# Modulation in four column groups, two thirds of it moved inside the first normalisation

## The edit

The 12 chunks are divided. Four (shift and scale of layer 0) stay in the modulation phase, eight are done inside n0, one in each of the tiles 1 to 8. In both places the eight matmuls of a chunk go to four column groups of 32 (the stationary operand is padded from 2 to 32 columns); ACT copies the four partial sums out of PSUM, one more matmul with a selector adds them up, and DVE adds the bias. Bias rows are loaded and result rows stored chunk by chunk, issued by GpSimd. sT is passed from one phase to the next through scratch. The selector is a new constant of two columns.

```diff
+    parts["msel"] = ((p % 32) == f)[:, 0:2]
...
+MOD_FIRST = [(0, n) for n in range(2 * D // HALF)]
+MOD_LATER = [(0, n) for n in range(2 * D // HALF, 3 * D // HALF)] + [(1, n) for n in range(3 * D // HALF)]
+
+
+class ModChunks:
...
+    def load(self, sp, i):
+        l, n = self.steps[i]
+        if i >= 2:
+            sp.wait_ge(self.mm_done, i - 1)
+        sp.dma_start(self.w[:, i % 2], self.A["mod_w"][l, :, n * HALF:(n + 1) * HALF].rearrange("(k p) n -> p k n", p=P)).then_inc(self.w_in[i % 2], 16)
+
+    def side(self, g, i):
+        l, n = self.steps[i]
+        if i >= 2:
+            g.wait_ge(self.row_done, i - 1)
+        for a in range(2):
+            g.dma_start(self.bias[a:a + 1, i % 2], self.A["mod_b"][l:l + 1, n * HALF:(n + 1) * HALF]).then_inc(self.bias_in[i % 2], 16)
+        if i >= 2:
+            self.store(g, i - 2)
+
+    def store(self, sp, i):
+        l, n = self.steps[i]
+        sp.wait_ge(self.row_done, i + 1)
+        sp.dma_start(self.S["mod"][:, l, n * HALF:(n + 1) * HALF], self.rows[:, i % 2]).then_inc(self.stored[i % 2], 16)
...
+    def products(self, pe, i):
+        pe.wait_ge(self.w_in[i % 2], 16 * (i // 2 + 1))
+        if i >= 2:
+            pe.wait_ge(self.part_done, i - 1)
+        for k in range(KD):
+            e = k % 4
+            mm = pe.matmul(self.acc[32 * e:32 * (e + 1), i % 2], self.sT[:, k], self.w[:, i % 2, k], start=(k < 4), stop=(k >= 4), tile_position=(0, 32 * e))
+        mm.then_inc(self.mm_done, 1)
+
+    def total(self, pe, i):
+        pe.wait_ge(self.part_done, i + 1)
+        if i >= 2:
+            pe.wait_ge(self.row_done, i - 1)
+        pe.matmul(self.out[:, i % 2], self.C["msel"], self.part[:, i % 2], start=True, stop=True).then_inc(self.sum_done, 1)
+
+    def parts(self, act, i):
+        act.wait_ge(self.mm_done, i + 1)
+        if i >= 2:
+            act.wait_ge(self.sum_done, i - 1)
+        act.copy(self.part[:, i % 2], self.acc[:, i % 2]).then_inc(self.part_done, 1)
+
+    def add(self, v, i):
+        v.wait_ge(self.bias_in[i % 2], 32 * (i // 2 + 1))
+        if i >= 2:
+            v.wait_ge(self.stored[i % 2], 16 * (i // 2))
+        v.wait_ge(self.sum_done, i + 1)
+        v.tensor_tensor(self.rows[:, i % 2], self.out[:, i % 2], self.bias[:, i % 2], ALU.add).then_inc(self.row_done, 1)
...
-                for a in range(2):
-                    sp.dma_start(bias[a:a + 1, :, :], A["mod_b"][:, :].rearrange("(a l) n -> a l n", a=1)).then_inc(c_in, 16)
-                for i, (l, n) in enumerate(steps):
-                    if i >= 2:
-                        sp.wait_ge(mm_done, i - 1)
-                    sp.dma_start(w[:, i % 2], A["mod_w"][l, :, n * HALF:(n + 1) * HALF].rearrange("(k p) n -> p k n", p=P)).then_inc(w_in[i % 2], 16)
-                sp.wait_ge(row_done, len(steps))
-                sp.dma_start(S["mod"], rows[:, :, :]).then_inc(out_done, 16)
-                sp.wait_ge(out_done, 16)
+                m.load(sp, 0)
+                m.load(sp, 1)
+                for i in range(2, n):
+                    m.load(sp, i)
+                sp.wait_ge(s_ready, 1)
+                sp.dma_start(S["sT"], sT[:, :, :]).then_inc(s_out, 16)
+                sp.wait_ge(s_out, 16)
...
-                    for k in range(KD):
-                        mm = pe.matmul(acc[:, i % 2], sT[:, k, :], w[:, i % 2, k], start=(k == 0), stop=(k == KD - 1))
-                    mm.then_inc(mm_done, 1)
...
+                for i in range(n):
+                    m.products(pe, i)
+                    if i >= 1:
+                        m.total(pe, i - 1)
+                m.total(pe, n - 1)
...
                     sp.dma_start(x[:, i % 2], src).then_inc(x_in[i % 2], 16)
+                    if mod is not None:
+                        if i == 1:
+                            sp.dma_start(sT[:, :, :], S["sT"]).then_inc(sT_in, 16)
+                            m.load(sp, 0)
+                            m.load(sp, 1)
+                        elif 3 <= i <= nm:
+                            m.load(sp, i - 1)
...
+                    if mod is not None and i >= 2:
+                        m.side(g, i - 2)
+                if mod is not None:
+                    m.finish(g)
...
+                    if mod is not None and 2 <= i < nm + 2:
+                        m.parts(act, i - 2)
...
+                    if mod is not None and i >= 3:
+                        m.add(v, i - 3)
                 evict(n - 1)
+                if mod is not None:
+                    m.add(v, nm - 1)
...
                     e.then_inc(turned, 1)
-
+                    if mod is not None and i >= 1:
+                        if i == 1:
+                            pe.wait_ge(sT_in, 16)
+                        if i <= nm:
+                            m.products(pe, i - 1)
+                        if i >= 2:
+                            m.total(pe, i - 2)
```

More of the change, by code:

```diff
@@ L123, in row_bcast, with __init__, finish @@
     return row.rearrange("(a n) -> a n", a=1).to_broadcast([P, row.shape[0]])
-def modulation(nc, A, S):
-    NCH = 3 * D // HALF
+MOD_FIRST = [(0, n) for n in range(2 * D // HALF)]
+MOD_LATER = [(0, n) for n in range(2 * D // HALF, 3 * D // HALF)] + [(1, n) for n in range(3 * D // HALF)]
+class ModChunks:
+    def __init__(self, f, A, C, S, steps, sT):
+        self.A, self.C, self.S, self.steps, self.sT = A, C, S, steps, sT
+        self.w = f.sb("xw", [P, 2, KD, HALF])
+        self.part = f.sb("xpart", [P, 2, HALF])
+        self.rows, self.bias = f.sb("xrows", [2, 2, HALF]), f.sb("xbias", [2, 2, HALF])
+        self.acc, self.out = f.ps("xacc", [P, 2, HALF]), f.ps("xout", [2, 2, HALF])
+        self.w_in, self.bias_in, self.mm_done, self.part_done = f.sem2("xw_in"), f.sem2("xbias_in"), f.sem("xmm_done"), f.sem("xpart_done")
+        self.sum_done, self.row_done, self.stored = f.sem("xsum_done"), f.sem("xrow_done"), f.sem2("xstored")
+    def load(self, sp, i):
[15 more added lines that the diff above has]
+        sp.dma_start(self.S["mod"][:, l, n * HALF:(n + 1) * HALF], self.rows[:, i % 2]).then_inc(self.stored[i % 2], 16)
+    def finish(self, sp):
+        n = len(self.steps)
+        self.store(sp, n - 2)
+        self.store(sp, n - 1)
+        for b in range(2):
+            sp.wait_ge(self.stored[b], 16 * (n // 2))
+    def products(self, pe, i):
[22 more added lines that the diff above has]
+        v.tensor_tensor(self.rows[:, i % 2], self.out[:, i % 2], self.bias[:, i % 2], ALU.add).then_inc(self.row_done, 1)
@@ L129, in modulation @@
+def modulation(nc, A, C, S):
     with Phase(nc, "mod") as f:
@@ L131, in modulation @@
         th = f.sb("th", [P, 2, KD])
[L132 to L139, removed]
+        sT = f.sb("sT", [P, KD, 32])
+        c_in, c_th, v_chain, s_ready, s_out = f.sem("c_in"), f.sem("c_th"), f.sem("v_chain"), f.sem("s_ready"), f.sem("s_out")
+        m = ModChunks(f, A, C, S, MOD_FIRST, sT)
+        n = len(MOD_FIRST)
         with nc.Block() as block:
@@ L145, in _ @@
                     sp.dma_start(cT[:, 1, :], col_view(A["c_ctx"], KD)).then_inc(c_in, 16)
-                for a in range(2):
-                    sp.dma_start(bias[a:a + 1, :, :], A["mod_b"][:, :].rearrange("(a l) n -> a l n", a=1)).then_inc(c_in, 16)
-                for i, (l, n) in enumerate(steps):
-                    if i >= 2:
-                        sp.wait_ge(mm_done, i - 1)
-                    sp.dma_start(w[:, i % 2], A["mod_w"][l, :, n * HALF:(n + 1) * HALF].rearrange("(k p) n -> p k n", p=P)).then_inc(w_in[i % 2], 16)
-                sp.wait_ge(row_done, len(steps))
-                sp.dma_start(S["mod"], rows[:, :, :]).then_inc(out_done, 16)
-                sp.wait_ge(out_done, 16)
+                m.load(sp, 0)
[5 more added lines that the diff above has]
+                sp.wait_ge(s_out, 16)
+            @block.gpsimd
+            def _(g):
+                for i in range(n):
+                    m.side(g, i)
+                m.finish(g)
             @block.scalar
             def _(act):
-                act.wait_ge(c_in, 64)
+                act.wait_ge(c_in, 32)
                 act.activation(th[:, :, :], cT[:, :, :], ACT.Tanh, scale=0.5).then_inc(c_th, 1)
+                for i in range(n):
+                    m.parts(act, i)
             @block.vector
@@ L163, in _ @@
                 ch = Chain(v, v_chain)
+                ch.done(v.memset(sT[:, :, :], 0.0))
                 v.wait_ge(c_th, 1)
                 ch.done(v.scalar_tensor_tensor(out=th[:, :, :], in0=th[:, :, :], scalar=1.0, in1=cT[:, :, :], op0=ALU.add, op1=ALU.mult))
[L167 to L171, removed]
+                v.tensor_scalar(sT[:, :, 0:2].rearrange("p k a -> p a k"), th[:, :, :], 0.5, None, ALU.mult).then_inc(s_ready, 1)
+                for i in range(n):
+                    m.add(v, i)
             @block.tensor
@@ L175, in _, with norm_turn @@
                 pe.wait_ge(s_ready, 1)
[L176 to L179, removed]
-                    for k in range(KD):
```

(20 more changed lines are left out.)

## The program it belongs to

```python
h_lat, h_ctx = x, ctx                                   # (1, 1024, 1024), (1, 256, 1024)
sc, scc = jax.nn.silu(c), jax.nn.silu(c_ctx)            # 1024 channels each
for i in range(DEPTH):                                  # two layers here
    ...
    sh, scl, gt = jnp.split(sc @ mod_w[i] + mod_b[i], 3, axis=-1)      # mod_w[i]: 1024 x 3072, float32
    shc, sclc, gtc = jnp.split(scc @ mod_w[i] + mod_b[i], 3, axis=-1)
    in_lat = rmsnorm(h_lat, norm_w[i]) * (1.0 + scl[:, None]) + sh[:, None]
    in_ctx = rmsnorm(h_ctx, norm_w[i]) * (1.0 + sclc) + shc
    ...
    h_lat = h_lat + gt[:, None] * o_lat
    if ctx_out:
        h_ctx = h_ctx + gtc * o_ctx
```

## Baseline

| what | value |
|---|---|
| time, median of 3 runs | 5577.92 us (5568.89 to 5586.09) |
| the profiled execution's own time | 5571.79 us |
| its span | 5570.0 us |
| TensorE, matmuls | 4343.8 us (78%) |
| VectorE (DVE) | 2556.8 us (46%) |
| ScalarE (ACT) | 1596.0 us (29%) |
| GpSimd (POOL) | 787.3 us (14%) |
| read from HBM | 586.57 MB |
| mean granted clock of TensorE | 0.884 |

### Its profile

How to read it: one execution, slowest core, us unless ns; L and a number is a source line. 1 busy time by engine, 2 the same in 40 slices (tenths; PEclk the granted TensorE clock), 3 DMA queues, 4 the chain that set the end, 5 groups by cost and what they waited for, 6 DMA issues and landing times. The chain is left out here.

```text
span 5570.0 us, 67310 instructions
## 1 busy us (share of the span) xinstructions
PE 4343.8 (78%) x26258; PEld 3342.2 (60%) x26258; DVE 2556.8 (46%) x4271; ACT 1596.0 (29%) x2988; POOL 787.3 (14%) x1010
## 2 busy tenths in 40 slices
PE   6599996996878799996678577627976976399994
PEld 1588885775764688885466477603555455266662
DVE  1355555996651376664421478646542231312212
ACT  0222221564221245553211233225432221111110
POOL 0000000111000130000100234223000200222321
PEclk9599998998988899998789788858997988599997
DMA  6222222223642100003422100010033025188895
GB/s 207 50 90 81 89 86 88 88 92 90 186 140 75 33 16 9 9 9 107 146 71 89 63 16 16 26 44 5 9 94 120 31 80 208 53 329 352 339 354 224
DMA packets 385651, 586.66 MB, mean 105 GB/s; under 512 B 101636, under 2 KB 276996, under 8 KB 359604
## 3 DMA queue, kind: packets, MB, share of 16 engines
q1 hardware_dynamic: 323192, 466.29, 24.9%
q0 software_dynamic: 55232, 116.01, 5.8%
q10 hardware_dynamic: 6912, 0.05, 0.1%
HBM read 586.57 MB, written 129.84 MB: 129 GB/s over the span
## 5 line engine op out<-in xcount | busy, mean ns | idle before, releaser
L1659 PE MATMUL mp_acc<-h0T,mp_w 128*128 128x512 f32 (+1 forms) x3456 | 663.6, 355 | 12.8 <-DVE mp_w L1715 12.8
L1659 PEld LDWEIGHTS mp_acc<-h0T,mp_w 128*128 128x128 f32 x3456 | 572.3, 190 | 104.1 <-DVE mp_w L1715 13.2
L1180 DVE TENSOR_REDUCE a_at_mx<-a_at_S 128x1 f32<-128x1280 f32 x128 | 190.9, 1492 | 192.2 <-PE a_at_S L1125 192.2
L320 PE MATMUL n_pt<-constants,n_xn 128*128 128x128 f32 x368 | 88.6, 424 | 195.4 <-DVE n_xn L307 195.4
L537 PE MATMUL m_out_acc<-m_out_w,m_out_a 128*128 128x512 f32 x864 | 203.0, 394 | 20.4 <-DVE m_out_a L599 20.4
L2501 PE MATMUL hg_O<-hg_v,hg_M 128*128 128x128 f32 x1024 | 151.6, 310 | 74.7 <-DVE hg_M L2441 74.4
L1722 DVE SCALAR_TENSOR_TENSOR mp_ca<-mp_u,m_cw,mp_ca 128x1284 f32<-128x1284 f32 x128 | 199.2, 1556 | 4.5
L320 PEld LDWEIGHTS n_pt<-constants,n_xn 128*128 128x128 f32 x368 | 72.0, 222 | 212.3 <-DVE n_xn L307 212.3
L2990 DVE SCALAR_TENSOR_TENSOR moe_sg<-moe_th,moe_gu 128x256 f32<-128x256 f32 x48 | 20.2, 421 | 389.4 <-ACT moe_th L2956 389.4
L1125 PE MATMUL a_at_S<-a_kT,a_qT 128*128 128x512 f32 (+1 forms) x768 | 179.8, 370 | 22.6 <-DVE a_at_pT L1167 3.1
L537 PEld LDWEIGHTS m_out_acc<-m_out_w,m_out_a 128*128 128x128 f32 x864 | 161.8, 189 | 58.1 <-DVE m_out_a L599 24.6
(11 more groups left out here) (552 smaller groups left out, 9270.0 us busy)
## 6 DMA issues: line engine op xcount, KB each, us to landing
mw_gate<-in_moe_w_gate_dram SPq DMA_DIRECT2D x32, 2048.0 KB, 15.1
mw_up<-in_moe_w_up_dram SPq DMA_DIRECT2D x32, 2048.0 KB, 20.1
mw_down<-in_moe_w_down_dram SPq DMA_DIRECT2D x32, 2048.0 KB, 12.3
mod_w<-in_mod_w_dram SPq DMA_DIRECT2D x12, 2048.0 KB, 8.0
mp_w<-in_m_in_w_dram SPq DMA_DIRECT2D x48, 512.0 KB, 4.1
scratch_cv<-mp_cv POOLq DMA_DIRECT2D x32, 640.0 KB, 3.2
scratch_sz<-mp_zo POOLq DMA_DIRECT2D x16, 640.0 KB, 3.7
ms_cx<-scratch_cv SPq DMA_DIRECT2D x8, 1280.0 KB, 6.1
```

What stands on the lines that cost most here:

```text
L320: e = pe.transpose(pt[:, i % 2, k], xn[:, i % 2, k * P:(k + 1) * P], C["ident"])
L1180: v.tensor_reduce(mx[:, i:i + 1], S[i % 2][:, :, :].rearrange("p b n -> p (b n)")[:, 0:nkeys], AX.X, ALU.max).then_inc(mx_done, 1)
L1659: mm = pe.matmul(pp[:, i % BANKS, 0:b - a], w[:, c % 2, k], h[:, k, a:b], start=(t == 0 and k == 0), stop=(t == 2 and k == KD - 1))
```

## A guess before measuring

The prediction took loads following one another at 290 to 320 GB/s as the bound: modulation ending near 48 us (was 117), n0 at about 135 (against 160), some 26 us saved, giving 5551 us, range 5532 to 5573.

## Measured

Run time went down by 0.59%.

The changed kernel took 5539.81 us (median of 5, 5537.31 to 5547.32), the kernel before 5573.26 us (5568.89 to 5586.09): the ratio is 0.9941, with an interval of 0.993 to 0.9952, so it is 27 to 39 us faster.

What follows compares the result with a forecast made beforehand.

Steps and rivals of the forecast that it cites:

- Loads and matmuls alternate on two buffers before, so neither is full: Modulation before: 7.9 us a chunk, about 8.0 us transfer alternating with 6.9 us matmuls, neither DMA nor TensorE ever full.
- Groups of 32 columns at least halve a chunk's matmuls, to about 3.5 us at full clock: Chunk matmuls: at least a halving expected, to about 3.5 us a chunk, from moe_gu's 64-column groups running at twice the rate.
- The loads then run at 290 to 320 GB/s: Chunk loads: follow one another, about 7 us a chunk; first four landed at about 37 us, phase ending near 48.
- The hand-over to the normalisation costs its 8 us again: Between modulation and n0: the hand-over costs 8 us again, as from 112.8 to 121.2 us before, store included.
- A tile of the normalisation takes about 9.5 us, and it ends at 135 us: n0: 22 MB at 300 GB/s, 73 us; 8 tiles of about 9.5 us, 6 us tail, ending about 135, against 160.
- The extra allowance for a low clock: n0 tiles: some slips expected, as transposes and products share TensorE at a granted clock of 0.55; tiles of about 9.5 us.
- Saved: 26 us: End of n0: about 135 us against 160 us, some 26 us saved.
- The later phases stay as they are: Phases after n0: no change expected.
- The groups might not overlap, and at a low clock the kernel would be slower, 5610 us: Rival: chunk holds TensorE 13.7 us, tile 17 us, n0 140 us, kernel about 5610 us; chance of slower 0.05.

Runs made afterwards that it cites:

- the second comparison: The changed kernel once more, unaltered, against the kernel before: 5537.58 us (5529.38 to 5540.79), ratio 0.9919 (0.9902 to 0.9935).

## Afterwards

### Why the prediction was right, and where it was wrong

The cause of the measured gain: the modulation phase computes a product of two rows with a large weight, which is loaded in 2 MB chunks into two buffers. While a chunk's eight matmuls ran one after the other for 6.9 us, its buffer could not be loaded again, so a pair of chunks cost a load and a chunk's matmuls, 8.0 + 6.9 us, and the DMA was busy for a share of 0.67 only. In four column groups the matmuls take 1.92 us at full clock, and the loads go on. **With the groups alone, all chunks left in the modulation phase, the first normalisation ended 26.2 us earlier and the kernel took 5555.0 us against 5577.3 us.** With the move alone, eight chunks done inside the normalisation but without groups, it ended 9.7 us earlier (5570.9 us), and with both 40.8 us earlier. The two parts added up give 35.9 us, which is not clearly less than 40.8, as two profiles of one kernel differ by 3.2 us at this point. What the traces do show is the rate of the loads inside the normalisation: 293 GB/s with the move alone, 402 GB/s with both.

Point by point:

- *Loads and matmuls alternate on two buffers before, so neither is full.* Right as to the alternation, but TensorE was nearly full: it was busy 87.3 of 94 us. Two chunks in a row took 14.85 us, the sum of 8.0 and 6.9; the mean of 7.9 us a chunk also holds slower pairs (16.8 us for the one that starts at 67.11 us). The run with groups alone shortens the matmuls and leaves the 2 MB loads on their two buffers (only the small bias loads and row stores go chunk by chunk), and a chunk fell from 7.9 to 6.2 us.
- *Groups of 32 columns at least halve a chunk's matmuls, to about 3.5 us at full clock.* Right in direction and too small in size: the passes of one chunk took 7.05 us in a single group of 32 columns and 1.92 us in four, a factor of 3.7. The estimate was read from groups of 64 columns in moe_gu, a stage of the expert layer. The Trainium skill, in "TensorEngine Tiling (Array Packing)", section "Theoretical Speedup", gives up to 4 times for 32 columns and up to 2 times for 64. The trace agrees with both: 3.7 here, and in moe_gu a pass of 256 columns every 0.11 us, where 0.43 us for 512 columns gives 0.21. At a granted clock of 0.50 to 0.54 a chunk took 3.4 to 3.6 us.
- *The loads then run at 290 to 320 GB/s.* This is the term that was mis-sized. For the first four chunks it was 335 GB/s: the fourth had landed by 33.2 us and not at 37, and the phase ended at 41.5 us and not at 48. Inside the normalisation, where x tiles and chunks keep more in flight, it was 402 GB/s in 32 us. The forecast had taken its rate from windows with 309 and 321 GB/s, in which the DMA was busy for shares of 0.83 and 0.89. The trace before had a higher one, 393 GB/s from 10 to 17 us, where both loads were in flight and no matmul had begun. The kernel runs on one core. The Trainium skill, in "DMA: Bandwidth & Descriptors", section "Bandwidth", has a lone core at 425 GB/s for a 16 MB load issued from GpSimd, and the trace's 402 GB/s, issued from SyncE, lies near that.
- *The hand-over to the normalisation costs its 8 us again.* Right: from the last bias addition to the first x tile's load it was 8.7 us (36.97 to 45.69), 8.5 us before.
- *A tile of the normalisation takes about 9.5 us, and it ends at 135 us.* It took 6.5 us, and the normalisation was over by 120.7 us. A chunk with its tile of x is 2.6 MB, which at 402 GB/s is 6.5 us, so the DMA sets this pace, and not TensorE, which was busy 22.3 of 32.4 us. Had TensorE set it, it would look as it did with the move alone, where it was busy 52.97 of 54 us and a tile took 8.95 us. The extra allowance for a low clock was not needed: two of the chunks in that stretch ran at a granted clock near 0.5 and took 3.38 and 3.48 us, and the tiles still came 6.5 us apart on average.
- *Saved: 26 us.* It was 40.8 us at the point where the normalisation ends (37.6 to 41.9 over two profiles of each kernel), and 33 us in the time (27 to 39), or 40 us between the medians of the second comparison (36 to 55).
- *The later phases stay as they are.* Not refuted, and not shown within some 6 us. In the first pair of profiles 41.5 us of lead at the start of the first layer's projections had become 34.5 us at the end. Most of it was lost around the hg scan, a later phase some 3.2 ms into the run. The unaltered kernel before, profiled twice, took 482.5 and 488.7 us for the stretch of that scan, so executions of one kernel differ by nearly as much as was lost there. But from the projections to the end both profiles of the changed kernel (5332.5 and 5336.6 us) were longer than both of the kernel before (5325.5 and 5331.7 us), if by only 0.8 us at the nearest. Two of each are too few to tell a small cost from chance.
- *The groups might not overlap, and at a low clock the kernel would be slower, 5610 us.* Without overlap, in the run with the move alone, the granted clock was 1.00 while TensorE was busy 52.97 of 54 us, and the kernel was still 4 to 15 us faster. The low clock on which this rival rested was that of the old normalisation, in which TensorE was busy 16.8 of 32 us. Without overlap the move gains little: eight chunks then hold TensorE for 8.95 us a tile inside the normalisation, where they took 7.9 us each before it, and what is gained is that the normalisation's own tiles pass in the same time.

The time of 5551 us was 11 us too high, the end of the normalisation 14 us too late (135 and not 120.7 us), both in the direction of the two mis-sized terms. That the time came out nearer than the phase is not to the forecast's credit: some 7 us of the lead at the projections were lost later, for which it had no term, and its base, 5577.9 us of three runs, was 4.7 us above the 5573.3 us of five.

What remains unused is seen in the trace. At the start of the normalisation, the third x tile's load was issued at 53.33 us, behind two chunks, and TensorE stood idle for 8.80 us. At its end the last row store holds the phase for 5 us. Who issues the row stores and bias loads was not tried by itself; what GpSimd's issuing costs or gives is therefore open. Why the loads on two buffers in the modulation phase, with groups alone, stay at 298 GB/s while those of the normalisation reach 402 was only argued from the number of transfers in flight; the 393 GB/s of the first two loads agrees with it.

```profile
67.89 1.97 PE L414 MATMUL n_pt<-constants,n_xn 128*128 128x128 f32 x8 [8.80 <-DVE n_xn L397]
```

This last line is the transpose of the third x tile in the changed kernel's timeline; in brackets is the idle time before it.

### What to carry to other kernels

Where two buffers alternate between load and matmuls, the loads are slowed by the matmuls although the DMA does not look full: add the two times and divide by the number of buffers before looking for bandwidth. Here (8.0 + 6.9) / 2 is 7.45 us, and undisturbed pairs of chunks took 14.85 us. A stationary operand of 32 columns or fewer with a long contraction can be spread over four column groups and summed by one selector matmul, at the cost of one PSUM copy (0.59 us here) and one matmul (1.02 us) a chunk. When a stage is to absorb transfers, size it by the best rate that the trace shows for large transfers that no buffer holds back (393 GB/s in the kernel before, and 402 came), and count its head and tail apart from the steady tiles.

### What the runs showed of the hardware

- Float32 matmuls, two passes each, overlap over four column groups almost fully: 16 passes in 1.92 us, where 16 passes in a single group took 7.05 us, both at a granted clock of 1.00. Chunks at a granted clock of 0.50 to 0.54 (the lower level, 1.2 GHz) took 3.4 to 3.6 us. The very first chunk also took 3.55 us, although the profile shows a granted clock of 1.00 from 16.0 to 19.5 us; that stays unexplained.
- One core loading from HBM held 402 GB/s over 32 us, with 2 MB chunks and 0.5 MB tiles issued from SyncE; the second profile of the changed kernel has 390 GB/s in the same window. Two 2 MB loads in flight moved 393 GB/s over 7 us in the kernel before.
- Two profiles of the same kernel differ by 6.2 us in the hg scan and by 3.2 us in the first 160 us, so a lead read at one landmark of one pair of traces is good to a few us only.

The windows of the very first chunk and of one at the lower level, in the changed kernel:

```profile
16.00:19.50 3.50, 3.47 (x16) 0.68 (x16) 0.00 (x0) 0.00 (x0) 0.00 (x0) 1.00 1.05 388
27.70:31.20 3.50, 3.45 (x17) 0.74 (x18) 0.00 (x0) 0.00 (x0) 0.00 (x0) 0.50 1.05 385
```
